# First layer: sample memory attention split into phases among the value norm and the prompt's attention

## What was changed

The sample attention of the first layer becomes phases. Keys (all eight in buffers of their own) are loaded at the start of the stage; values are loaded by the SP queue into the weight buffers that the input projection has left. Key transposes and scores run after the norm's sums and before the transposes of `v`; the maximum, exponent and normalisation stand among the copies of `v` and the gating. The value products come before the fifth score tile of the prompt, the merging transposes before the seventh. The query tile lies in two pieces behind the input in `x_hi` and `x_lo`, and VectorE clears it instead of GpSimd. The second layer calls the same phases one after another, as before.

```diff
+        MA = {"k": region(arena, 7616, NB, 2, 256), "kt": region(arena, 11712, 2, 2, MEM), "p": region(arena, 12736, 256),
+              "v": [region(walt, 4096 * (b // 4) + 512 * (b % 4), 2, 256) for b in range(NB)],
+              "q": [x[:, :].rearrange("p (b m) -> p b m", b=NB) for x in q_mem],
+              "pt": region(arena, 7616, 2, P), "sums": region(arena, 7936, 16 * P, parts=8), "qt": qm_a,
+              "key_bank": 0, "score_bank": 2, "sum_banks": (0, 1, 6, 7), "merge_bank": 1, "v_in": "v_in0", ...
...
 def pool_stage2(pool):
...
+            for b in range(NB):
+                pool_mem_key(pool, 0, MA, mem_a, b)
             pool.wait_ge(*out_of(7))
...
-            pool.wait_ge(u_free, 1)
-            pool.wait_ge(v_out, 16)
-            pool_mem_first(pool, 0, MA, mem_a)
             pool_att(pool, att_first, ua)
-            pool_mem_rest(pool, 0, MA, mem_a)
...
 def pe_stage2(pe):
...
             pe_ln_first(pe)
+            pe.wait_ge(*out_of(T_OUTA - 1))
+            pe_mem_keys(pe, MA, mem_a)
             pe.wait_ge(v_normed, KA)
...
             pe.wait_ge(vt_read, 10)
-            pe.wait_ge(*out_of(T_OUTA - 1))
+            pe.wait_ge(mem_a["normed"], 1)
...
             mm.then_inc(km_turned, 1)
+            pe_mem_probs(pe, MA, mem_a)
             pe.wait_ge(mix_read, KA)
             pe.wait_ge(km_read, 1)
-            pe_att(pe, att_first, ua)
+
+            def samples(pe, n):
+
+                if n == 4:
+                    pe_mem_values(pe, MA, mem_a)
+                    pe.wait_ge(mem_a["normed"], 2)
+                elif n == 6:
+                    pe_mem_merge(pe, MA, mem_a)
+                elif n == 9:
+                    pe.wait_ge(mem_a["merged"], 1)
+
+            pe_att(pe, att_first, ua, samples)
             pe.wait_ge(ua["lo"], 4)
-            pe_mem(pe, MA, mem_a)
             meet(pe, 2)
...
 def act_stage2(act):
...
             act_mean(act, 1, 1, AW, WHOLE, slice(4, 6))
+            act_mem_key(act, MA, mem_a, 0)
             act_std(act, 1, WHOLE)
+            act_mem_key(act, MA, mem_a, 1)
             for m in range(KA):
                 act.wait_ge(scaled, m + 1)
                 nc.scalar.activation(v_t[:, m, :], v_t[:, m, :], ACT.Identity,
                                      bias=lnp[:, 70 + m:71 + m]).then_inc(v_normed, 1)
+                act_mem_key(act, MA, mem_a, m + 2)
+            act_mem_exp(act, MA, mem_a)
...
-            act_att(act, att_first, ua, no_prep)
-            act_mem(act, MA, mem_a)
+            act_att(act, att_first, ua, lambda act, n: act_mem_sums(act, MA, mem_a) if n == 4 else None)
...
 def dve_stage2(dve):
...
+            dve.wait_ge(*out_of(T_OUTA - 1))
+            for x in q_mem:
+                ins = nc.vector.memset(x[:, :], 0.0)
+            ins.then_inc(mem_a["q_ready"], 1)
+            dve_mem_queries(dve, MA, mem_a)
             dve_var(dve, 1, 2, AW, WHOLE, slice(6, 8))
...
+            dve_mem_max(dve, MA, mem_a)
             for n in range(10):
...
+            dve_mem_norm(dve, MA, mem_a)
...
+            dve_mem_probs(dve, MA, mem_a)
             for n in (KA - 2, KA - 1):
                 ins = gated_lo(n)
             ins.then_inc(u_free, 1)
-            dve_att(dve, att_first, ua, no_prep)
-            dve_mem(dve, MA, mem_a)
+
+            def samples(dve, n):
+                if n == 4:
+                    dve_mem_sums(dve, MA, mem_a)
+                elif n == 7:
+                    dve_mem_merge(dve, MA, mem_a)
+
+            dve_att(dve, att_first, ua, samples)
...
 def sp_stage2(sp):
+            sp.wait_ge(tile_done, tiles_through(W_OUTA - 1))
+            for b in range(NB):
+                mem_value(sp, 0, MA, mem_a, b)
             sp.wait_ge(vt_read, 10)
```

More of the change, by code:

```diff
@@ L198, in build @@
               sb("ks1", [P, 2, 2, SEQ], F32R, at=addr["walt"] + 4 * 6144)]
+        q_mem = [sb(f"q_mem{i}", [P, NB * P], F32, at=addr[x] + 4 * KA * TOK) for i, x in enumerate(("x_hi", "x_lo"))]
         kcs = sb("kcs", [P, NG, 2, 32], F32R, at=addr["lnbuf"] + 4 * 4096)
@@ L1222, in pt_place, with no_prep, pe_att @@
             return att["pt"][:, at:at + j["n"] * j["tiles"]].rearrange("p (c x) -> p c x", x=P * j["tiles"])
-        def pe_att(pe, att, sm):
+        def no_prep(eng, n):
+            return
+        def pe_att(pe, att, sm, before=no_prep):
             items, jobs = att["items"], att["jobs"]
@@ L1227, in pe_att @@
             for n in range(len(items) + SUM_LAG):
+                before(pe, n)
                 if n < len(items):
@@ L1414, in pool_att @@
                     ins.then_inc(sm["normed"], 1)
-        def no_prep(eng, n):
-            return
         def act_samples(act, k0):
@@ L1432, in mem_sems, with k_arrival @@
             return {k: sem(f"{name}_{k}") for k in
-                    ("k_in0", "k_in1", "k_in2", "k_in3", "v_in", "q_ready", "turned", "kt_ready", "scored", "max_ready", "exp_done", "normed",
+                    ("k_in0", "k_in1", "k_in2", "k_in3", "v_in0", "v_in1", "q_ready", "turned", "kt_ready", "scored", "max_ready", "exp_done", "normed",
                      "p_turned", "pt_ready", "summed", "merged")}
-        def k_buffer(M, b):
-            return b % M["k"].shape[1]
+        def k_arrival(M, sm, b):
+            n = M["k"].shape[1]
+            if n == NB:
+                return sm["k_in0"], M["past"]["k_in0"] + 16 * NB
+            return sm[f"k_in{b % n}"], M["past"][f"k_in{b % n}"] + 16 * (b // n + 1)
         def pool_mem_key(pool, l, M, sm, b):
@@ L1443, in pool_mem_key, with mem_value, pe_mem_keys @@
                 pool.wait_ge(sm["turned"], M["past"]["turned"] + b - n + 1)
-            pool.dma_start(M["k"][:, b % n, :, :], kv[b, :, :, 0:256]).then_inc(sm[f"k_in{b % n}"], 16)
-        def pool_mem_value(pool, l, M, sm, b):
+            pool.dma_start(M["k"][:, b % n, :, :], kv[b, :, :, 0:256]).then_inc(sm["k_in0" if n == NB else f"k_in{b % n}"], 16)
+        def mem_value(eng, l, M, sm, b):
             kv = w["cache_mem_kv"][l].rearrange("b (p s) c h d -> b p s (c h d)", s=2)
[L1448 to L1461, removed]
+            eng.dma_start(M["v"][b], kv[b, :, :, 256:512]).then_inc(sm[f"v_in{l}"], 16)
+        def pe_mem_keys(pe, M, sm, between=None):
             def score(b):
@@ L1466, in score @@
                 for tt in range(2):
-                    mm = nc.tensor.matmul(ps[:, 0, 0:MEM], M["q"][:, tt, b, :], M["kt"][:, b % 2, tt, :],
+                    mm = nc.tensor.matmul(ps[:, M["score_bank"], 0:MEM], M["q"][tt][:, b, :], M["kt"][:, b % 2, tt, :],
                                           start=b == 0 and tt == 0, stop=b == NB - 1 and tt == 1)
@@ L1471, in pe_mem @@
             for b in range(NB):
-                kb = k_buffer(M, b)
-                pe.wait_ge(sm[f"k_in{kb}"], M["past"][f"k_in{kb}"] + 16 * (b // M["k"].shape[1] + 1))
+                pe.wait_ge(*k_arrival(M, sm, b))
                 if b >= 2:
@@ L1477, in pe_mem @@
                     for s in range(2):
-                        mm = nc.tensor.transpose(ps[:, 4 + b % 2, (2 * tt + s) * P:(2 * tt + s + 1) * P],
-                                                 M["k"][:, kb, s, tt * P:(tt + 1) * P], ident)
+                        mm = nc.tensor.transpose(ps[:, M["key_bank"] + b % 2, (2 * tt + s) * P:(2 * tt + s + 1) * P],
+                                                 M["k"][:, b % M["k"].shape[1], s, tt * P:(tt + 1) * P], ident)
                 mm.then_inc(sm["turned"], 1)
@@ L1485, in pe_mem, with pe_mem_probs @@
             score(NB - 1)
+        def pe_mem_probs(pe, M, sm):
             pe.wait_ge(sm["normed"], M["past"]["normed"] + 1)
@@ L1489, in pe_mem, with pe_mem_values, pe_mem_merge @@
             mm.then_inc(sm["p_turned"], 1)
+        def pe_mem_values(pe, M, sm):
             pe.wait_ge(sm["pt_ready"], M["past"]["pt_ready"] + 1)
-            pe.wait_ge(sm["v_in"], M["past"]["v_in"] + 16 * NB)
+            pe.wait_ge(sm[M["v_in"]], 16 * NB)
             for x in range(2 * NB):
                 b, tt = x // 2, x % 2
-                product(ps[0:8, x // 4, x % 4 * P:(x % 4 + 1) * P],
-                        [(M["pt"][:, s, 8 * x:8 * x + 8], M["v"][:, b, s, tt * P:(tt + 1) * P]) for s in range(2)],
-                        sm["summed"] if x == 2 * NB - 1 else None)
+                product(ps[0:8, M["sum_banks"][x // 4], x % 4 * P:(x % 4 + 1) * P],
+                        [(M["pt"][:, s, 8 * x:8 * x + 8], M["v"][b][:, s, tt * P:(tt + 1) * P]) for s in range(2)],
+                        sm["summed"] if x in (NB - 1, 2 * NB - 1) else None)
+        def pe_mem_merge(pe, M, sm):
             pe.wait_ge(sm["exp_done"], M["past"]["exp_done"] + 2)
@@ L1499, in pe_mem, with act_mem_key, act_mem_exp, act_mem_sums @@
             for x in range(2 * NB):
-                mm = nc.tensor.transpose(ps[:, 7, 8 * x:8 * x + 8], M["sums"][:, x * P:(x + 1) * P], ident[0:8, 0:8])
```

(72 more changed lines are left out.)

## What the kernel has to compute

```python
def mem_attend(q, mem_kv):
    s = jnp.einsum('bthd,bmhd->bhtm', q, mem_kv[:, :, 0]).astype(jnp.float32) * (MEM_HEAD_DIM ** -0.5)
    p = jax.nn.softmax(s, axis=-1).astype(q.dtype)
    return jnp.einsum('bhtm,bmhd->bthd', p, mem_kv[:, :, 1])

def mixer_a(x, mem_kv, w_in, ln_g, ln_b, w_s, b_s, w_out):
    proj = x @ w_in
    uv = jax.nn.gelu(proj[..., :2 * A_WIDTH])
    u = uv[..., :A_WIDTH]
    v = layer_norm(uv[..., A_WIDTH:], ln_g, ln_b)
    mixed = spatial_gate(u.reshape(...), v.reshape(...), w_s, b_s)
    q_mem = proj[..., 2 * A_WIDTH:].reshape(B, T, MEM_HEADS, MEM_HEAD_DIM)
    o_mem = mem_attend(q_mem, mem_kv).reshape(B, T, MEM_WIDTH)
    return jnp.concatenate([mixed.reshape(B, T, A_WIDTH), o_mem], axis=-1) @ w_out, v
```

## Where the time went without the edit

| | |
|---|---|
| median of 3 runs | 2015.55 us (2013.89 to 2022.38) |
| the profiled execution: its time, its span | 2018.79 us, 2017.0 us |
| granted TensorE clock, mean of the span | 0.945 of full speed |
| PE busy | 1818.7 us (90%) |
| DVE, ACT, POOL busy | 727.2 (36%), 639.1 (32%), 456.3 us (23%) |
| chain that ended last, by engine | PE 79%, DVE 9%, ACT 4%, issue 3% |

### Profiler output for the unedited kernel

How to read it: one execution, slowest core, us unless ns; L and a number is a source line. 1 busy time by engine, 2 the same in 40 slices (tenths; PEclk the granted TensorE clock), 3 DMA queues, 4 the chain that set the end, 5 groups by cost and what they waited for, 6 DMA issues and landing times.

```text
span 2017.0 us, 30872 instructions
## 1 busy us (share of the span) xinstructions
PE 1818.7 (90%) x12488; PEld 1545.8 (77%) x12488; DVE 727.2 (36%) x1409; ACT 639.1 (32%) x1213; POOL 456.3 (23%) x517
## 2 busy tenths in 40 slices
PE   2999997779999999999998898878888999999997
PEld 2555896359899999999997655444446899999996
DVE  2223414424522222244112434344443542223325
ACT  2223323323532133133223322244443353113312
POOL 0000023616510011233204100132232641001124
PEclk9999998689999999999999889777899999999999
DMA  8231321612223223323306443200001223322331
GB/s 268 98 131 42 111 88 44 218 51 65 82 85 84 84 84 89 97 65 102 114 13 179 164 181 126 52 11 11 12 1 42 81 69 101 84 84 84 84 84 45
DMA packets 147972, 176.94 MB, mean 88 GB/s; under 512 B 6221, under 2 KB 139481, under 8 KB 144889
## 3 DMA queue, kind: packets, MB, share of 16 engines
q1 hardware_dynamic: 138568, 113.24, 19.2%
q0 software_dynamic: 9296, 62.21, 8.7%
HBM read 166.61 MB, written 15.05 MB: 90 GB/s over the span
## 4 chain that ended last, share of the span: by engine, by line
PE 79%; DVE 9%; ACT 4%; issue 3%; SPq 2%; POOL 1%; DMA 1%; DVEq 0%; ACTq 0%; POOLq 0%; PEldq 0%
PE ps L325 40%; PE ps L306 14%; PE ps L1282 4%; PE ps L486 4%; PE ps L966 3%; PE ps L970 3%; PE ps L1246 2%; PE ps L1266 2%; DVE resid L603 2%; DVE arena L950 1%; SPq L885 1%; PE ps L1275 1%; DVE rstd L452 1%; DVE x_lo L608 1%; DVE w_lo L291 1%
## 5 line engine op out<-in xcount | busy, mean ns | idle before, releaser
L325 PE MATMUL ps<-x_hi,w_hi 128*128 128x272 f32 x1248 | 361.7, 290 | 12.1 <-DVEq L241 6.7
L325 PE MATMUL ps<-x_hi,w_lo 128*128 128x272 f32 x1248 | 360.6, 289 | 0.0
L325 PE MATMUL ps<-x_lo,w_hi 128*128 128x272 f32 x1248 | 360.0, 288 | 0.0
L291 DVE TENSOR_TENSOR w_lo<-w_raw,w_hi 128x2048 fp32r<-128x2048 f32 (+1 forms) x94 | 217.1, 2310 | 208.2 <-ACT w_hi L286 208.0
L325 PE MATMUL ps<-h_lo,w_hi 128*128 128x272 f32 x896 | 258.5, 289 | 0.0
L325 PE MATMUL ps<-h_hi,w_hi 128*128 128x272 f32 x896 | 258.2, 288 | 0.0
L325 PE MATMUL ps<-h_hi,w_lo 128*128 128x272 f32 x896 | 257.6, 287 | 0.0
L325 PEld LDWEIGHTS ps<-x_hi,w_hi 128*128 128x128 f32 x1248 | 236.6, 190 | 14.0 <-DVEq L241 7.4
L325 PEld LDWEIGHTS ps<-x_lo,w_hi 128*128 128x128 f32 x1248 | 236.6, 190 | 0.0
L325 PEld LDWEIGHTS ps<-x_hi,w_lo 128*128 128x128 f32 x1248 | 236.6, 190 | 0.0
L286 ACT ACTIVATE w_hi<-w_raw 128x2048 fp32r<-128x2048 f32 (+1 forms) x94 | 177.7, 1891 | 162.2 <-PE ps L325 159.2
(11 more groups left out here) (387 smaller groups left out, 3307.5 us busy)
## 6 DMA issues: line engine op xcount, KB each, us to landing
w_raw<-in_w_up SPq DMA_DIRECT2D x32, 1024.0 KB, 5.4
w_raw<-in_w_down SPq DMA_DIRECT2D x32, 1024.0 KB, 5.7
out_win_s<-in_cache_win_kv SPq DMA_DIRECT2D x8, 1016.0 KB, 14.8
w_raw<-in_w_in_a SPq DMA_DIRECT2D x7, 1024.0 KB, 5.3
w_raw<-in_w_kv_shared SPq DMA_DIRECT2D x6, 1024.0 KB, 5.0
arena<-in_cache_win_kv POOLq DMA_DIRECT2D x5, 1024.0 KB, 10.1
w_raw<-in_w_mem_kv SPq DMA_DIRECT2D x4, 1024.0 KB, 6.7
w_raw<-in_w_out_a SPq DMA_DIRECT2D x4, 1024.0 KB, 5.0
```

What stands on the lines that cost most here:

```text
L291: nc.vector.tensor_tensor(w_lo[:, par, 0:n], w_raw[:, par, 0:n], w_hi[:, par, 0:n].bitcast(F32), ALU.subtract).then_inc(split_ready, 1)
L325: mm = nc.tensor.matmul(ps[:, bank + half, 0:HALF], lhsT, rhs, start=k == 0 and x == 0, stop=k == nk - 1 and x == 2)
```

## Forecast, written ahead of the run

The first mixer was taken as one chain with TensorE idle for long stretches, so time removed before the output projection comes off the end. Terms: -30 + 4 + 1.5 - 3 = -27.5, so 1988 us, range 1977 to 1999.

## On the chip

Run time went down by 1.3%.

| | before | after |
|---|---|---|
| median | 2015.24 us (4 runs, 2013.89 to 2022.38) | 1991.18 us (4 runs, 1987.66 to 1993.65) |
| ratio to before, 95% interval | | 0.9872 (0.9845 to 0.9900) |
| the profiled execution: its time, its span | 2018.79, 2017.0 us | 1991.66, 1989.7 us |
| granted clock, mean of the span | 0.945 | 0.953 |
| PE, DVE, ACT, POOL busy | 1818.7, 727.2, 639.1, 456.3 us | 1808.7, 731.6, 638.8, 446.5 us |

What follows compares the result with a forecast made beforehand.

Steps and rivals of the forecast that it cites:

- the pause: TensorE's 12.82 us wait for the value norm: moving key copies, scores and normalisation into it was to add 4 us.
- the gap: TensorE's 8.03 us idle behind the first four score tiles: values (7.15 us) and a copy fill it, about 0.
- merge and clock: Later score tiles: merging transposes add 1 to 2 us; part of the attention at full clock gives -3 us.
- the tail: Sample attention from the prompt's last subtraction to the output projection: about 32.3 us, some 2 stay, so -30 us.
- The way to slower: Keys do not overlap (19 us); half clock costs mixing 13, values 7: near 2025 us; chance of slower 0.02.

## Afterwards

### Why the prediction was right in its sum and off by 6 us in one step

**Main cause: the sample attention's tail behind the prompt's attention went, and with it TensorE's wait for GpSimd.** From the prompt's last subtraction to the output projection the kernel took 32.3 to 32.5 us before and 1.03 us after. The prediction had -30 us for this step; it was -31.3 and -31.4. Against it stands a longer pause at the value norm. From the last eviction of the input projection to the MLP's first eviction, the change saves 23.5 us in two traces of one chip (195.74 to 172.24) and 25.5 in the traces of the measured result (198.15 to 172.69); the medians differ by 24.1 us (2015.24 to 1991.18), where 27.5 had been forecast.

**The sum came near in part by luck.** In the two traces of one chip the pause missed its term by +5.9 us (+9.9 for +4), the gap by +0.3, merge and clock together by +1.6 (+0.1 for -1.5), and the tail by -1.4. The transposes and mixing (-1.0) and the way from the output projection to the MLP (-1.4) had no term at all. So gains that were not forecast, or not in full, gave back 3.8 us of the misses.

**How much of that is the loads.** With all computing left behind the prompt's attention, and only the loads taken off GpSimd and issued early (and the query tile cleared later), this stretch was already 14.5 to 16.9 us shorter and the kernel took 1999.45 us, ratio 0.9947. GpSimd no longer issues loads and clears a tile while TensorE waits 8 us for its first normalised tile, and the tail, without waits for keys, is 27.9 us. Moving the phases brings the other 9 us of the stretch (181.27 to 172.24, on two chips), net of what the pause costs.

**The step that failed: the pause was mis-sized, +4 us forecast, +10 measured.** The prediction counted ScalarE's key copies, took it that two fit ahead of the bias adds, and gave nothing for clearing and filling the query tile on VectorE. In fact the four small query copies, 0.74 us elsewhere, took 5.03 us, because GpSimd subtracts the mean at the same time: six instructions of about 1.38 us each (8.26 / 6), and the copies went at nearly their pace, 1.17 to 1.28 us each. The multiplication behind them took 1.80 us instead of 0.73. With GpSimd made to wait until the queries were copied, and nothing else changed, the copies took 0.74 us, the multiplication 0.73, and the transposes of `v` started 4.3 to 4.5 us sooner, although the sample values were loading all the while; that kernel took 1981.79 us, ratio 0.9856. The Trainium skill's page SBUF — State Buffer, section Who interferes with whom, says that a VectorE copy can enter a mode that uses the port pair shared with GpSimd, that one instruction holds the pair to its end while the other is blocked, and that transfers do not contend with engines. The traces agree: a copy took up to 1.28 us beside GpSimd's subtractions and 0.18 beside the value transfers alone.

The rest of the pause, 5.6 us, is read from the trace of that kernel with the waiting GpSimd: clearing and copying ahead of the variance 1.0 us, the bias adds alternating with five key copies 2.9, the last key copy and score behind them 1.6. The forecast had 3 us for the key copies and 1 us for the last score, its maximum and the normalisation, which was near. The normalisation showed behind the transposes: the mixing waited 1.90 us for it, where it had waited 0.97 to 1.34 us for copies of `v`; the transposes made up for that, as they took 4.15 us instead of 5.29 and 6.02, granted 1.00 instead of 0.73 and 0.61.

**The gap: right.** About 0 was forecast for the value products in place of the 8 us wait; from the first score tile to the first transposed probabilities it was +0.3 us in both comparisons, 12.6 us for 12.3. That the products cost nothing there does not mean that hiding them earns their length. With products, sums and merge put back behind the attention, the first transposed probabilities moved up 8.1 to 8.5 us and the tail grew by 10.8 to 10.9, and the stretch to the MLP was only 2.0 to 2.7 us longer. By whole times on one chip the loss was 9 us (1996.39 against 1987.14, the ratios' intervals overlapping); the spans of the two traces differ by 5.4 us, half of it outside the stretch, and the cause of that was not settled.

**Merge and clock: half shown.** The merge took 1.2 us, as forecast. A gain of 3 us was forecast for score tiles at the full clock; it is not shown: from the first transposed probabilities to the last subtraction it is 33.7 us in both traces after, the merge included, and 36.5 and 33.5 in two before. The granted clock in it stayed low, 0.70 against 0.66 on one chip. A clock gain came where none was forecast: in the transposes of `v`, as said, and in the output projection, where the first 13 us were granted 1.00 instead of 0.87 and the first 192 products took 24.4 us instead of 25.9.

**The way to slower did not come.** It had the key work add 19 us to the pause, and a sparse pause halve the clock of the mixing. The pause grew by 10 us, and only some 4.5 of them are key copies and scores; with them TensorE was busy for 17.64 us of the pause instead of 2.40, and transposes and mixing were granted 1.00 instead of 0.88.

### What to carry to other kernels

Work that is moved into a pause of one engine lands beside what the others do there; look for VectorE copies and two-input operations beside a running GpSimd instruction first, and keep small ones out of that time or make GpSimd start behind them. When loads sit in the program of an engine that also computes, try moving them alone before anything else: here that alone gave 11 of 24 us by whole times and 14.5 of 23.5 in the stretch concerned. Filling a gap is worth what the filled work would have cost elsewhere less what it delays, so the gap's other remedy (here, taking the loads off GpSimd) has to be priced without the filling.

### What the runs showed of the hardware that was not expected

- A copy of 64x32 elements took about as long as a whole GpSimd instruction beside it: four copies 5.03 us beside six subtractions, 0.74 us without; the same in all four traces that had them side by side.
- With TensorE busy throughout (13.50 of 13.50 us) the score tiles were granted only 0.62 of the full clock, while the mixing ahead of them, busy for 11.58 of 14.60 us, had 1.00.
- The granted clock at the start of the output projection differs with what ran ahead of it: 1.00 in all three traces where the score tiles end just before it, 0.82 to 0.87 in the five where sample products and their merge do.
